# Expert stage of a mixture-of-experts layer: VectorE makes the gated values and the low part of the turned gated values one weight chunk sooner in its order

## The chip, the core and the metric

The kernel runs on one core of a Trainium2 chip. The metric is device time in microseconds (us) of one execution, lower is better. The core has five engines that run their own instruction streams and wait for each other through semaphores: TensorE (PE in the profile, its weight loads PEld), VectorE (DVE), ScalarE (ACT), GpSimd (POOL) and SyncE (SP, which issues most transfers).

## The reference

One layer with two parts: a token mixer (three head groups, input and output projection), then a hierarchical mixture of experts with 1024 tokens, 16 experts, two chosen per token. Only the second part is touched here. Each expert does this on its tokens `t` (1024 values each), with 512 hidden values:

```python
def expert_step(acc, inp):
    wg, wu, wd, cw = inp
    hidden = jax.nn.silu(t @ wg) * (t @ wu)
    return acc + cw[:, None].astype(t.dtype) * (hidden @ wd), None
```

`wg` and `wu` are 1024x512, `wd` is 512x1024, all float32. `hidden` is what this text calls the gated values.

## The kernel before, in words

The token rows are sorted by expert into 31 tiles of 128 rows. A tile belongs to one expert; the weights of a tile lie in one of two buffers (tiles of even and of odd number), and SyncE loads new ones (three transfers of 2 MB) only where the expert changes. Tile numbers here run from 0 to 30.

Every float32 operand is split into a high part (`hi`, a rounded copy) and a low part (`lo` = value - `hi`), and each product is made of three: hi x hi, hi x lo, lo x hi. The weights of a tile are split in 12 chunks of 128x1024 values: chunks 0 to 3 of the gate, 4 to 7 of the up weights, 8 to 11 of the down weights. ScalarE makes `w_hi` of each chunk (line 1392), VectorE makes `w_lo` (line 1894; 11 of 12), GpSimd one `w_lo` (line 2201). Both lie in a ring of 6 places (`RING`), so ScalarE may start a chunk only when TensorE is done with the chunk six before it.

The order in which all engines take the chunks is written out by hand:

```python
ORDER = ([(c, 0) for c in range(4, 8)] + [(0, 1), (1, 1)] + [(c, 0) for c in range(8, 12)]
         + [(2, 1), (3, 1)])
```

A pair is (chunk, 1 for the next tile). Its places are called p: p 0 to 3 are the up chunks of this tile, p 4 and 5 the first two gate chunks of the next tile, p 6 to 9 the down chunks of this tile, p 10 and 11 the last two gate chunks of the next. GpSimd makes the `w_lo` of p 3. The last tile has an order of its own (up, then down).

What TensorE does in one tile, in its order: it turns (transposes) the token rows of the next tile (line 998), makes p 0 to p 4, turns the gated values `hid` of this tile (line 1039, four transposes), makes p 5, then the down chunks p 6 to 9, then p 10 and 11. A chunk is six matmuls of 512 columns (lines 1009 to 1011 for gate and up; 1025, 1026 and 1030 for down). The first down chunk needs the turned gated values in both parts: `hidT_hi` by ScalarE (line 1421) before line 1025, `hidT_lo` by VectorE (line 1894) before line 1030.

What VectorE does in one tile, in its order: it scales the output rows `Y` of the tile before (lines 1915, 1916), makes the low part `XT_lo` of the next tile's turned rows (two instructions, which wait for ScalarE's `XT_hi`, line 1396), then `w_lo` of p 4 to 7, the gated values `hid` = `sil` x up product (line 1940, which waits for TensorE's last up matmul and ScalarE's silu `sil`), `w_lo` of p 8 and 9, `hidT_lo`, `w_lo` of p 10 and 11, and the `w_lo` of p 0 to 2 of the next tile. An engine takes its instructions in this order, whatever is ready.

Of the kernel before, what the change touches and what calls it, by code (L numbers as in the profile page):

```python
# [132 lines left out]
def build(nc, a, out):  # L133
# [23 lines left out]
    with ExitStack() as ctx:  # L157
# [1289 lines left out]
        def _(v):  # L1447
# [448 lines left out]
            def lo_chunk(i, s, p, c, nxt):  # L1896

                if by_pool(p):
                    return
                v.wait_ge(hi_up, CHUNKS * (2 * i + s) + AHEAD + p + 1)  # L1900
                less_hi(w_lo[:, place(p)], weights(c, 1 - s if nxt else s),
                        w_hi[:, place(p)]).then_inc(lo_dve, 1)

            def x_lo(j, s, half):
                v.wait_ge(x_hi_up, 2 * j + half + 1)
                flat = lambda ap: ap[:, 4 * half:4 * half + 4, :].rearrange("p k q -> p (k q)")
                less_hi(flat(XT_lo[s]), PS[:, half, :], flat(XT_hi[s])).then_inc(x_lo_up, 1)

            def y_tile(i, s, done):

                j = 2 * i + s
                v.wait_ge(chunk_mm, CHUNKS * j + done)
                if not isinstance(i, int) or i >= 1:
                    v.wait_ge(y_out[s], 16 * i)
                V.tensor_copy(row_out[:, s:s + 1], slot_row[:, bass.ds(j, 1)])
                V.scalar_tensor_tensor(Y[:, s, :], PS[:, 5:7, :].rearrange("p b e -> p (b e)"),
                                       slot_w[:, bass.ds(j, 1)], g2v, ALU.mult,
                                       ALU.mult).then_inc(y_up, 1)

            def hidden_lo(j):  # L1920
                v.wait_ge(hid_hi_up, j + 1)
                less_hi(hidT_lo[:].rearrange("p k q -> p (k q)"), PS[:, 4, :],
                        hidT_hi[:].rearrange("p k q -> p (k q)")).then_inc(hid_lo_up, 1)

            def expert(i, s, first, last):
                j = 2 * i + s
                if not first:
                    y_tile(i - 1 + s, 1 - s, DOWN_DONE)
                if not last:
                    for half in range(2):  # L1930
                        x_lo(j + 1, 1 - s, half)
                    rows_of(j, s, i)
                order = LAST_ORDER if last else ORDER
                for p in range(4, len(order)):
                    if p == (7 if last else 8):
                        v.wait_ge(chunk_mm, CHUNKS * j + UP_DONE)
                        v.wait_ge(sil_up, j + 1)
                        if not first:
                            v.wait_ge(hT_mm, j)
                        V.tensor_tensor(hid[:], PS[:, 3, :], sil[:], ALU.mult).then_inc(hid_up, 1)  # L1940
                    if p == 10:
                        hidden_lo(j)
                    lo_chunk(i, s, p, *order[p])
                if last:
                    hidden_lo(j)
                else:
                    for p in range(4):
                        lo_chunk(i + s, 1 - s, p, *ORDER[p])
# [3 lines left out]
            def rows_of(j, s, i):  # L1952


                v.wait_ge(xg_in[s], 16 * i + 16)
                V.tensor_copy(row_in[:, s:s + 1], slot_row[:, bass.ds(j + 2, 1)])                    .then_inc(row_in_up, 1)
# [7 lines left out]
            for p in range(4):  # L1964
                lo_chunk(0, 0, p, *ORDER[p])
            expert(0, 0, True, False)
            expert(0, 1, False, False)
            with v.Fori(1, TILES // 2) as i:
                for s in range(2):
                    expert(i, s, False, False)  # L1970
# [295 lines left out]
```

## Time and profile before

| what | value |
|---|---|
| median of three runs | 1372.61 us (1372.3 to 1375.31) |
| the profiled execution | 1373.22 us, span 1371.5 us |
| PE, DVE, ACT, POOL busy | 89%, 63%, 51%, 29% of the span |
| expert stage | about 740 to 1343 us of the span |

The span is the time from the first to the last instruction of the profiled execution. Start times in the rows below count from the start of the span. A matmul of 512 columns is shown as 0.39 us long, but matmuls are pipelined: in an unbroken row one starts every 0.227 us, so it is the starts that are compared.

### The profile page before, as it was taken

How to read it: one execution, taken by the hardware profiler on the slowest of the kernel's cores; microseconds unless marked ns; L12 is line 12 of the kernel's file. 1: busy time of each engine (PE TensorE's matmuls, PEld its weight loads, DVE VectorE, ACT ScalarE, POOL GpSimd, SP SyncE). 2: the span in 40 equal slices, each digit the busy share in tenths (PEclk: the TensorE clock that was granted, in tenths of full speed). 3: DMA queues.
4: the chain of work that ended last, by engine and by line, in shares of the span. 5: the costliest groups of instructions: out<-in, count | busy, mean ns of one | idle time of the engine just before them, and what ended most of it. 6: DMA issues, size and time to landing. Idle time of an engine off the chain costs nothing.

```text
span 1371.5 us, 17840 instructions
## 1 busy us (share of the span) xinstructions
PE 1226.5 (89%) x6132; PEld 958.0 (70%) x6132; DVE 870.6 (63%) x1199; ACT 697.4 (51%) x966; POOL 394.4 (29%) x361
## 2 busy tenths in 40 slices
PE   2799999999998899999963898999999999999980
PEld 2679887787776777645543677887777778877760
DVE  5498634454354565321125698888899888888962
ACT  5411244433332655401111676777778777777752
POOL 5400100212122910043321232443333444433323
PEclk9889999999999999999975999999999999999995
DMA  9836212222105160031114999897677273726327
GB/s 311 260 123 215 93 31 71 62 63 62 54 32 185 54 239 17 1 110 61 77 47 139 390 372 371 276 364 273 224 239 245 61 245 61 231 50 214 87 46 260
DMA packets 110261, 216.50 MB, mean 158 GB/s; under 512 B 5114, under 2 KB 49242, under 8 KB 110082
## 3 DMA queue, kind: packets, MB, share of 16 engines
q1 hardware_dynamic: 100052, 180.01, 37.1%
q0 software_dynamic: 9488, 33.20, 10.1%
q10 hardware_dynamic: 672, 2.62, 0.5%
q8 instruction: 32, 0.52, 0.2%
q14 instruction: 17, 0.14, 0.0%
HBM read 180.10 MB, written 35.72 MB: 157 GB/s over the span
## 4 chain that ended last, share of the span: by engine, by line
PE 62%; DVE 13%; DMA 10%; issue 8%; ACT 5%; POOL 1%; SPq 0%; DVEq 0%; ACTq 0%; POOLq 0%
PE PS L968 8%; PE PS L726 5%; DMA wg<-in_expert_w_gate 4%; PE PS L727 4%; PE PS L728 4%; PE PS L1030 4%; DVE w_lo L1894 4%; PE PS L1025 4%; PE PS L1026 4%; PE PS L888 3%; PE PS L863 3%; PE PS L1011 3%; PE PS L1009 3%; PE PS L1010 3%; PE PS L778 3%
## 5 line engine op out<-in xcount | busy, mean ns | idle before, releaser
L1009 PE MATMUL PS<-w_hi,XT_hi 128*128 128x512 f32 x496 | 200.9, 405 | 6.5 <-DVE w_lo L1894 5.1
L1011 PE MATMUL PS<-w_hi,XT_lo 128*128 128x512 f32 x496 | 195.7, 394 | 0.0
L1010 PE MATMUL PS<-w_lo,XT_hi 128*128 128x512 f32 x496 | 195.6, 394 | 0.0
L2201 POOL TENSOR_TENSOR w_lo<-wu,w_hi 128x1024 fp32r<-128x1024 f32 x31 | 74.4, 2401 | 362.9 <-ACT w_hi L1392 362.9
L1392 ACT ACTIVATE w_hi<-wu 128x1024 fp32r<-128x1024 f32 x124 | 131.6, 1063 | 49.9 <-PE PS L1030 41.4
L1894 DVE TENSOR_TENSOR w_lo<-wg,w_hi 128x1024 fp32r<-128x1024 f32 x124 | 145.9, 1218 | 11.4 <-ACT w_hi L1392 9.2
L1894 DVE TENSOR_TENSOR w_lo<-wd,w_hi 128x1024 fp32r<-128x1024 f32 x124 | 145.8, 1218 | 2.1 <-ACT w_hi L1392 2.1
L1392 ACT ACTIVATE w_hi<-wg 128x1024 fp32r<-128x1024 f32 x124 | 124.5, 1059 | 25.0 <-DMA wg<-in_expert_w_gate 24.4
L1392 ACT ACTIVATE w_hi<-wd 128x1024 fp32r<-128x1024 f32 x124 | 124.0, 1062 | 1.2
L1894 DVE TENSOR_TENSOR w_lo<-wu,w_hi 128x1024 fp32r<-128x1024 f32 x93 | 110.9, 1219 | 13.7 <-ACT w_hi L1392 10.1
L726 PE MATMUL PS<-hT_hi,w_t_hi 128*128 128x512 f32 x272 | 113.2, 416 | 2.9 <-DVE w_t_lo L1513 2.9
L1009 PEld LDWEIGHTS PS<-w_hi,XT_hi 128*128 128x128 f32 x496 | 94.3, 190 | 25.4 <-issue 3.6
L1011 PEld LDWEIGHTS PS<-w_hi,XT_lo 128*128 128x128 f32 x496 | 94.4, 190 | 20.4
L727 PE MATMUL PS<-hT_lo,w_t_hi 128*128 128x512 f32 x272 | 107.8, 396 | 0.0
L728 PE MATMUL PS<-hT_hi,w_t_lo 128*128 128x512 f32 x272 | 107.5, 395 | 0.0
L1010 PEld LDWEIGHTS PS<-w_lo,XT_hi 128*128 128x128 f32 x496 | 94.5, 191 | 17.9
L1025 PE MATMUL PS<-w_hi,hidT_hi 128*128 128x512 f32 x248 | 97.5, 393 | 0.7 <-ACT hidT_hi L1421 0.7
L1026 PE MATMUL PS<-w_lo,hidT_hi 128*128 128x512 f32 x248 | 97.3, 392 | 0.0
L968 PE MATMUL PS<-wo_a,PT 128*128 128x512 f32 x192 | 85.0, 592 | 0.0
L1030 PE MATMUL PS<-w_hi,hidT_lo 128*128 128x512 f32 x248 | 79.9, 403 | 0.0
L1894 DVE TENSOR_TENSOR XT_lo<-PS,XT_hi 128x512 fp32r<-128x512 f32 x62 | 40.0, 686 | 51.5 <-ACT XT_hi L1396 51.5
L2072 POOL TENSOR_TENSOR dk<-dk,PT 128x512 f32<-128x512 f32 x15 | 20.5, 1366 | 165.4 <-ACT dk L1205 97.9
(318 smaller groups left out, 2355.0 us busy)
## 6 DMA issues: line engine op xcount, KB each, us to landing
wg<-in_expert_w_gate SPq DMA_DIRECT2D x16, 2048.0 KB, 14.9
wu<-in_expert_w_up SPq DMA_DIRECT2D x16, 2048.0 KB, 14.1
wd<-in_expert_w_down SPq DMA_DIRECT2D x16, 2048.0 KB, 14.8
ada<-in_w_ada SPq DMA_DIRECT2D x16, 1024.0 KB, 5.4
w_t<-in_w_in SPq DMA_DIRECT2D x17, 512.0 KB, 4.2
ada_first<-in_w_ada SPq DMA_DIRECT2D x8, 1024.0 KB, 10.8
X<-in_x SPq DMA_DIRECT2D x1, 4096.0 KB, 21.7
acc_rows<-X SPq DMA_DIRECT2D x8, 512.0 KB, 2.6
```

The lines of the kernel that those rows point to most:

```text
L726: mm(o, hi[:, k, :], hT_hi[:, k, half], start=(k == 0), stop=False)
L727: mm(o, hi[:, k, :], hT_lo[:, k, half], start=False, stop=False)
L728: return mm(o, lo[:, k, :], hT_hi[:, k, half], start=False, stop=(k == K - 1))
L968: m = mm(PS[:, t % 2 * 2 + h, :], PT[:, k, tokens(t)], w[:, h * CH:(h + 1) * CH], start=(k == 3), stop=(k == 2))
L1009: mm(o, XT_hi[s][:, k, :], hi, start=(k == 0), stop=False)
L1010: mm(o, XT_hi[s][:, k, :], lo, start=False, stop=False)
L1011: m = mm(o, XT_lo[s][:, k, :], hi, start=False, stop=(k == K - 1))
L1025: mm(o, hidT_hi[:, k, :], w_hi[:, place(p), h, :], start=(k == 0), stop=False)
L1026: mm(o, hidT_hi[:, k, :], w_lo[:, place(p), h, :], start=False, stop=False)
L1030: m = mm(PS[:, 5 + h, :], hidT_lo[:, k, :], w_hi[:, place(p), h, :], start=False, stop=(k == FC - 1))
L1392: A(w_hi[:, place(p)], weights(c, s), ACT.Copy).then_inc(hi_up, 1)
L1894: return V.tensor_tensor(dst, src, hi.bitcast(F32), ALU.subtract)
```

## The change

In VectorE's order of a tile, the instruction that makes `hid` moves from before p 8 to before p 7, and the one that makes `hidT_lo` from before p 10 to before p 9. The last tile had `hid` before p 7 already and its `hidT_lo` at the end; it stays as it was. No instruction is added or removed, and no other engine's order is touched.

```diff
                 for p in range(4, len(order)):
-                    if p == (7 if last else 8):
+                    if p == 7:
                         v.wait_ge(chunk_mm, CHUNKS * j + UP_DONE)
                         v.wait_ge(sil_up, j + 1)
                         if not first:
                             v.wait_ge(hT_mm, j)
                         V.tensor_tensor(hid[:], PS[:, 3, :], sil[:], ALU.mult).then_inc(hid_up, 1)
-                    if p == 10:
+                    if p == 9:
                         hidden_lo(j)
                     lo_chunk(i, s, p, *order[p])
```

VectorE's order of tile 1 before (`wg`, `wu`, `wd` are gate, up and down weights; the names in brackets are the semaphores that an instruction waits for):

```order
 L1956 COPY row_in<-slot_row 128x1 [waits xg_in1]
 L1894 TENSOR_TENSOR w_lo<-wg,w_hi 128x1024 [waits hi_up] x2
 L1894 TENSOR_TENSOR w_lo<-wd,w_hi 128x1024 [waits hi_up] x2
 L1940 TENSOR_TENSOR hid<-PS,sil 128x512 [waits hT_mm,sil_up,chunk_mm]
 L1894 TENSOR_TENSOR w_lo<-wd,w_hi 128x1024 [waits hi_up] x2
 L1894 TENSOR_TENSOR hidT_lo<-PS,hidT_hi 128x512 [waits hid_hi_up]
 L1894 TENSOR_TENSOR w_lo<-wg,w_hi 128x1024 [waits hi_up] x2
 L1894 TENSOR_TENSOR w_lo<-wu,w_hi 128x1024 [waits hi_up] x3
```

And VectorE's order of the same tile in the changed kernel:

```order
 L1956 COPY row_in<-slot_row 128x1 [waits xg_in1]
 L1894 TENSOR_TENSOR w_lo<-wg,w_hi 128x1024 [waits hi_up] x2
 L1894 TENSOR_TENSOR w_lo<-wd,w_hi 128x1024 [waits hi_up]
 L1940 TENSOR_TENSOR hid<-PS,sil 128x512 [waits hT_mm,sil_up,chunk_mm]
 L1894 TENSOR_TENSOR w_lo<-wd,w_hi 128x1024 [waits hi_up] x2
 L1894 TENSOR_TENSOR hidT_lo<-PS,hidT_hi 128x512 [waits hid_hi_up]
 L1894 TENSOR_TENSOR w_lo<-wd,w_hi 128x1024 [waits hi_up]
 L1894 TENSOR_TENSOR w_lo<-wg,w_hi 128x1024 [waits hi_up] x2
 L1894 TENSOR_TENSOR w_lo<-wu,w_hi 128x1024 [waits hi_up] x3
```

One `w_lo` of a down chunk that stood before `hid` now stands behind it, and one that stood before `hidT_lo` stands behind that. Between the two there are two `w_lo` as before. All 30 tiles but the last change in this way.

## Rows read from the trace of the kernel before

**Rows 1.** Busy time per engine, clock and DMA, 22 tiles of the expert stage
```profile
889.86:1292.34 402.48, 398.85 (x1848) 320.75 (x1849) 362.30 (x397) 310.60 (x352) 155.21 (x110) 1.00 0.62 196
```

**Rows 2.** Waits of the same stretch: who for whom, total us, times, longest
```profile
DVE XT_lo L1894 <- ACT XT_hi L1396: 35.7, 22, 1.6
...
PEld PS L1039 <- DVE hid L1940: 13.5, 23, 0.6
PEld PS L1030 <- DVE hidT_lo L1894: 7.2, 22, 0.4
PE PS L1039 <- DVE hid L1940: 3.5, 21, 0.2
```

**Rows 3.** Timeline of one steady tile, PE and ACT: start, length, instruction, idle before
```profile
997.70 0.39 PE L1011 MATMUL PS<-w_hi,XT_lo 128*128 128x512 f32 x1
...
999.06 0.39 PE L1011 MATMUL PS<-w_hi,XT_lo 128*128 128x512 f32 x1
...
999.60 0.66 PE L1039 MATMUL PS<-ident,hid 128*128 128x128 f32 x4 [0.15 <-DVE hid L1940]
...
1000.29 0.60 ACT L1421 ACTIVATE hidT_hi<-PS 128x512 fp32r<-128x512 f32 x1 [1.10 <-PE PS L1039]
...
1001.49 0.39 PE L1025 MATMUL PS<-w_hi,hidT_hi 128*128 128x512 f32 x1
...
1002.18 0.39 PE L1026 MATMUL PS<-w_lo,hidT_hi 128*128 128x512 f32 x1
...
1002.47 0.73 PE L1030 MATMUL PS<-w_hi,hidT_lo 128*128 128x512 f32 x2
...
1003.04 0.39 PE L1025 MATMUL PS<-w_hi,hidT_hi 128*128 128x512 f32 x1
...
1004.41 0.39 PE L1025 MATMUL PS<-w_hi,hidT_hi 128*128 128x512 f32 x1
```

**Rows 4.** Timeline of the same tile, VectorE, and ScalarE's silu
```profile
996.59 2.36 DVE L1894 TENSOR_TENSOR w_lo<-wd,w_hi 128x1024 fp32r<-128x1024 f32 x2
998.86 0.68 DVE L1940 TENSOR_TENSOR hid<-PS,sil 128x512 f32<-128x512 f32 x1
999.46 2.35 DVE L1894 TENSOR_TENSOR w_lo<-wd,w_hi 128x1024 fp32r<-128x1024 f32 x2
1001.73 0.68 DVE L1894 TENSOR_TENSOR hidT_lo<-PS,hidT_hi 128x512 fp32r<-128x512 f32 x1
1002.33 2.35 DVE L1894 TENSOR_TENSOR w_lo<-wg,w_hi 128x1024 fp32r<-128x1024 f32 x2
...
1008.21 0.15 DVE L1915 COPY row_out<-slot_row 128x1 uint32 x1
...
1010.06 0.60 ACT L1404 ACTIVATE sil<-PS 128x512 f32<-128x512 f32 x1 [1.66 <-PE PS L1011]
...
1011.18 1.29 DVE L1894 TENSOR_TENSOR XT_lo<-PS,XT_hi 128x512 fp32r<-128x512 f32 x2 [1.63 <-ACT XT_hi L1396]
```

**Rows 5.** Timeline of the last tile, around its gated values
```profile
1326.14 0.39 PE L1011 MATMUL PS<-w_hi,XT_lo 128*128 128x512 f32 x1
1326.57 0.69 DVE L1940 TENSOR_TENSOR hid<-PS,sil 128x512 f32<-128x512 f32 x1 [0.37 <-PE PS L1011]
1328.01 0.60 ACT L1421 ACTIVATE hidT_hi<-PS 128x512 fp32r<-128x512 f32 x1 [2.49 <-PE PS L1039]
1328.63 0.69 DVE L1894 TENSOR_TENSOR hidT_lo<-PS,hidT_hi 128x512 fp32r<-128x512 f32 x1 [0.25 <-ACT hidT_hi L1421]
```

**Rows 6.** Timeline, tiles 0 to 5 and 28: gated values, TensorE, gate weights' arrival
```profile
775.09 0.66 PE L1039 MATMUL PS<-ident,hid 128*128 128x128 f32 x4 [1.02 <-DVE hid L1940]
812.10 0.66 PE L1039 MATMUL PS<-ident,hid 128*128 128x128 f32 x4 [0.58 <-DVE hid L1940]
845.49 2.01 ACT L1392 ACTIVATE w_hi<-wg 128x1024 fp32r<-128x1024 f32 x2 [1.76 <-DMA wg<-in_expert_w_gate]
851.88 0.66 PE L1039 MATMUL PS<-ident,hid 128*128 128x128 f32 x4 [2.07 <-DVE hid L1940]
865.18 2.02 ACT L1392 ACTIVATE w_hi<-wg 128x1024 fp32r<-128x1024 f32 x2
870.84 0.68 DVE L1940 TENSOR_TENSOR hid<-PS,sil 128x512 f32<-128x512 f32 x1
...
1291.60 0.68 DVE L1940 TENSOR_TENSOR hid<-PS,sil 128x512 f32<-128x512 f32 x1
```

**Rows 7.** Busy time, clock and DMA share of the stage's first part and end
```profile
825.00:845.00 20.00, 18.53 (x87) 14.91 (x87) 16.47 (x19) 14.12 (x16) 5.77 (x7) 1.00 1.04 373
845.00:865.00 20.00, 17.93 (x79) 14.48 (x78) 15.48 (x16) 13.91 (x16) 3.77 (x5) 0.91 1.04 374
```

**Rows 8.** Issue of the gate weights at 844.09 us, us to landing
```profile
wg<-in_expert_w_gate SPq DMA_DIRECT2D x1, 2048.0 KB, 20.9
```

## The prediction, made before the changed kernel ran

> **What bounds the kernel now.** I looked first at the busy time of the stretch that repeats, from TensorE's turn of the gated values in tile 6 to that in tile 28 [rows 1]. The columns are length, busy time of TensorE, its weight loads, VectorE, ScalarE and GpSimd, granted clock, DMA share, GB/s. TensorE is busy 398.85 of 402.48 us, at full clock, while VectorE is busy 362.30 us and the DMA share is 0.62. So TensorE is the bound of these 22 tiles, and only what makes it wait, or what it does, counts. Its few waits come next [rows 2]: for `hid` (line 1039) and, on its weight load, for `hidT_lo` (line 1030). Both are things that the change makes sooner. The listed idle, 3.5 us, is not the price: matmuls are shown 0.39 us long and start every 0.227, so 0.16 us of a stall hides behind the one before.
>
> I price the two stalls by starts in one tile [rows 3]. The last matmul of p 4 starts at 999.06; the first transpose could start 0.23 later, at 999.29, and starts at 999.60: 0.31 us. The idle listed is 0.15 here and 3.5 / 21 = 0.17 in the mean [rows 2], so the mean stall is **0.33 us**. The first down chunk goes from 1001.49 to 1003.04, 1.55 us; the next one, which waits for nothing, from 1003.04 to 1004.41, 1.37 us: **0.18 us**. Together 0.51 us in a tile of 18.29 us ((1291.60 - 870.84) / 23 tiles, [rows 6]).
>
> VectorE has room: in each tile it stands idle 1.63 us before `XT_lo`, for ScalarE, which waits for TensorE [rows 4], 35.7 us in 22 tiles [rows 2].
>
> **The change, step by step, in the tile of rows 3 and 4.** A `w_lo` takes 1.13 us in VectorE's row (996.59 to 998.86 for two).
>
> Step 1, `hid`. VectorE comes to it 1.13 us sooner, at 997.73 instead of 998.86. But it needs the last up matmul, which starts at 997.70. How long that takes to release `hid`, the last tile shows, where the order has `hid` at p 7 already: from 1326.14 to 1326.57, 0.43 us, with 0.37 us of idle [rows 5]. So `hid` starts at 998.13, with a **new wait of 0.40 us** on VectorE. From the start of `hid` to the first transpose it is 0.74 us (998.86 to 999.60), so TensorE could turn at 998.87. It gets there at 999.29. The first stall goes, with 0.42 us to spare.
>
> Step 2, what is queued behind the new wait. The `w_lo` of p 7 and p 8 stand behind `hid`, then `hidT_lo`. `hid` occupies 0.60 us, two `w_lo` 2.27 us: `hidT_lo` can start at 1001.00, where it stood at 1001.73. Its input `hidT_hi` starts 0.69 us behind the first transpose, at 999.98, and releases `hidT_lo` 0.62 us later (1328.01 to 1328.63, [rows 5]), at 1000.60: it is not late. From `hidT_lo` to line 1030 is 0.74 us again (1001.73 to 1002.47), so 1001.74. TensorE gets there 2.81 us behind its first transpose (999.60 to 1002.18, and 0.23), at 1002.10. The second stall goes too, with 0.36 us for the matmul and 0.13 us for its weight load, which runs one matmul ahead.
>
> Step 3, the chunks made later. The `w_lo` of p 7 is done at 999.87 (998.73 and 1.13), where before it was done at 998.86, that of p 9 at about 1002.8 where TensorE takes it at 1005. Nobody waits for either.
>
> Step 4, the rest of VectorE's tile. From 1001.00: `hidT_lo` 0.60, the `w_lo` of p 9 1.13, and the five that follow as before, 5.88 us (1002.33 to 1008.21). `Y` starts about 0.40 us later than it did, while `XT_hi` comes 0.49 us sooner (the 0.31 of this tile and the 0.18). The idle before `XT_lo` falls from 1.63 to about 0.74 us, and still ends by ScalarE's release. So VectorE doesn't become the bound, and the tile shrinks by 0.51 us to 17.78.
>
> VectorE takes its instructions in order, and the wait for the up product blocks every `w_lo` behind it; that speaks against the change, and the 0.40 us above is its price in this trace. The Trainium skill, TensorE: Matmul & The Clock Gate, section on the 16 sub-arrays, says the same of VectorE and ScalarE (strict FIFO), and that TensorE can pull a weight load ahead of running matmuls. By the second half of that rule the 0.18 us goes only if `hidT_lo` is there one matmul before line 1030, so the whole second stall hangs on the thin 0.13 us.
>
> Step 5, the first tiles. In tiles 0 to 5 the DMA share is 1.04 [rows 7], the transfers never rest, and ScalarE waits for the gate weights of the next tile (1.76 us in tile 4, [rows 6]). What tiles 0 to 3 gain is handed back there, since with full DMA the weights arrive no sooner. The weights taken at 865.18 in tile 5 were issued at 844.09 and landed 20.9 us later [rows 8], at 865.0: they bound tile 5 as well. What is left is the way from arrival to turn: VectorE is late with `hid` there, no wait for the up product adds to it, and one `w_lo` less stands in it. Tile 5 had a stall of 0.31 only, but TensorE comes to it early by what tile 4 gave (TensorE waited 2.07 us there, of which 1.13 goes). So the turn of tile 5 comes 1.13 us sooner, and no more. This is the term I know least. If the weights came sooner as their issue does, tiles 0 to 5 would keep at the turn 1.13 (tile 0, idle 1.02 and the hidden 0.16, of which one `w_lo` goes), 0.35, 0.74 (0.58 and 0.16), 1.13, 1.13 and 0.31 us [rows 6], and 0.18 each at line 1030: 5.9 us instead of 1.13 and 0.18. The clock could add to it: behind the wait of tile 4 the granted clock of the 20 us is 0.91 [rows 7], so some 1.8 us of it at less than full speed. If tile 5's arrival took it all, 0.
>
> **The sum.** 1.13 + 0.18 (tile 5's line 1030) + 24 tiles (6 to 29) x 0.51 = 13.6 us. Against the profiled execution: 1373.2 - 13.6 = 1359.6. The median of the runs before lies 0.6 us below the profiled one, so **1359.0 us**, 1.0% faster.
>
> **The rivals.**
> A. Only the first stall goes. The release of line 1030 has 0.13 us to spare for the weight load, less than the error of the chain of releases in steps 1 and 2. Then 1.13 + 24 x 0.33 = 9.1 us: 1363.5. For it: the thin margin; against it: `hidT_lo` comes 0.73 us sooner and the stall was 0.33 on the weight load, so even a miss of the margin gives most of it back.
> B. The first tiles keep their gain: 5.9 us, with 24 x 0.51 = 12.2 us together 18.1: 1354.5 (1352.7 with the clock's 1.8). For it: the waits for DMA are short, and a shorter wait in tile 4 may leave the clock up; against it: DMA share 1.04.
> C. The change does nothing measurable: the stall moves on within the tile, for example TensorE waits at the next chunk for a `w_lo`, or weights that arrive late eat all of it: 1372.6. Against it: steady tiles have margins over 2 us on each `w_lo` and 0.62 DMA share.
> D. Slower: VectorE becomes the bound. Without its idle time a tile costs it 18.29 - 1.63 = 16.66 us. With the new wait of 0.40 that is 17.06, below TensorE's 17.78. It decides from a new wait of 1.12 us on, and the kernel is slower than before from 1.63 us on. The longest that an engine waits for a product in this tile is ScalarE before `sil`, 1.66 us [rows 4]; with that, and the 0.25 us that the last tile shows before `hidT_lo` [rows 5], a tile takes 18.57 us, 24 x 0.28 = 6.7 us more: 1379.3. Against it: both waits are bounded by the rows of the last tile, 0.37 and 0.25.
>
> **How the numbers follow.** My forecast has 0.64, A 0.12, B 0.14, C 0.06, D 0.04. The forecast's own range is 1357 to 1361.5. The range for all reaches from B to beyond A: 1354.5 to 1364.5, leaving out most of C and D. 0.2% of this kernel, 2.7 us, is about what a measurement can tell from no change. Faster by more: 0.90; within: 0.06; slower: 0.04.
>
> **What would show it.** The distance of two `hid` in steady tiles falls from 18.29 to 17.78 (step 2 failing alone: 17.96). The waits of TensorE for `hid` and of its weight load for `hidT_lo` are gone in tiles 6 to 29. `hid` waits about 0.4 us for the last up matmul, and the idle before `XT_lo` is about 0.7 us. The turn of tile 5 comes about 1.1 us sooner than 871.6, tile 4's wait falls to about 1.1 us or splits. I would be wrong if a wait of TensorE at a `w_lo`, or of VectorE over 1.1 us at `hid`, shows in the steady tiles.

## The result, and the profile after

| | before | changed |
|---|---|---|
| median of four runs | 1373.96 us (1372.3 to 1375.69) | 1359.84 us (1358.16 to 1361.25) |
| profiled execution, span | 1373.22, 1371.5 us | 1358.16, 1356.3 us |

The ratio is 0.9893, 95% interval 0.9877 to 0.9909: 1.1% faster. The forecast was 1359.0 us, 13.6 us below the median of three runs that was known then (1372.61 us); between the medians of four runs it is 14.1 us.

The busy times from the turn of tile 6 to that of tile 28, which answer to [rows 1], in the same columns:

```profile
887.80:1277.94 390.14, 390.14 (x1850) 324.12 (x1849) 362.43 (x397) 310.70 (x352) 155.28 (x110) 1.00 0.63 202
```

The 22 tiles take 390.14 us, 17.73 each, where they took 402.48 (18.29 each). TensorE is busy all of it, still at full clock. VectorE's 362.4 us did not change. Who waited for whom in this stretch (answers to [rows 2]; total, times, longest):

```profile
ACT sil L1404 <- PE PS L1011: 36.5, 22, 1.7
ACT w_hi L1392 <- PE PS L1030: 25.6, 88, 0.3
DVE XT_lo L1894 <- ACT XT_hi L1396: 19.0, 22, 0.9
ACT hidT_hi L1421 <- PE PS L1039: 16.3, 22, 0.7
DVE hid L1940 <- PE PS L1011: 6.9, 22, 0.3
```

Both waits of TensorE are gone from the list; no row of PE or PEld is left. In their place VectorE waits for the up product (`hid`, 0.31 us a tile), and its idle before `XT_lo` fell from 35.7 to 19.0 us. One steady tile, which answers to [rows 3, 4]: start, length, instruction, idle before.

```profile
992.61 0.39 PE L1011 MATMUL PS<-w_hi,XT_lo 128*128 128x512 f32 x1
993.97 0.39 PE L1011 MATMUL PS<-w_hi,XT_lo 128*128 128x512 f32 x1
993.98 0.59 PEld L1039 LDWEIGHTS PS<-ident,hid 128*128 128x128 f32 x4
994.20 0.60 PE L1039 MATMUL PS<-ident,hid 128*128 128x128 f32 x4
994.56 0.48 PE L1009 MATMUL PS<-w_hi,XT_hi 128*128 128x512 f32 x1
...
996.73 0.39 PE L1026 MATMUL PS<-w_lo,hidT_hi 128*128 128x512 f32 x1
996.95 0.62 PE L1030 MATMUL PS<-w_hi,hidT_lo 128*128 128x512 f32 x2
...
993.04 0.69 DVE L1940 TENSOR_TENSOR hid<-PS,sil 128x512 f32<-128x512 f32 x1 [0.31 <-PE PS L1011]
995.91 0.68 DVE L1894 TENSOR_TENSOR hidT_lo<-PS,hidT_hi 128x512 fp32r<-128x512 f32 x1
...
999.92 3.49 DVE L1894 TENSOR_TENSOR w_lo<-wu,w_hi 128x1024 fp32r<-128x1024 f32 x3
1005.53 1.29 DVE L1894 TENSOR_TENSOR XT_lo<-PS,XT_hi 128x512 fp32r<-128x512 f32 x2 [0.86 <-ACT XT_hi L1396]
```

The first transpose (994.20) starts 0.23 us behind the last matmul of p 4 (993.97), as in an unbroken row, and line 1030 starts 0.22 behind line 1026. `hid` starts 0.43 us behind the start of the last up matmul (992.61), as the last tile had shown [rows 5]. The weight load of the transposes starts 0.22 us ahead of them (993.98), and the next chunk starts 0.36 us behind the first transpose (994.56). In the tile of [rows 3] the weight load waited for `hid` and started together with the transposes, and the next chunk came 0.41 us behind the first:

```profile
999.60 0.42 PEld L1039 LDWEIGHTS PS<-ident,hid 128*128 128x128 f32 x4 [0.57 <-DVE hid L1940]
...
1000.01 0.48 PE L1009 MATMUL PS<-w_hi,XT_hi 128*128 128x512 f32 x1
```

The first tiles, bound by transfers. The turn of tiles 4 and 5, the take-up of the gate weights in tile 5 (ScalarE's first `w_hi` made from them), and tile 5's first line 1030 (the first three rows answer to [rows 6]):

```profile
850.17 0.66 PE L1039 MATMUL PS<-ident,hid 128*128 128x128 f32 x4 [1.21 <-DVE hid L1940]
864.56 2.01 ACT L1392 ACTIVATE w_hi<-wg 128x1024 fp32r<-128x1024 f32 x2 [2.33 <-DMA wg<-in_expert_w_gate]
869.81 0.66 PE L1039 MATMUL PS<-ident,hid 128*128 128x128 f32 x4 [1.22 <-DVE hid L1940]
...
872.68 0.30 PEld L1030 LDWEIGHTS PS<-w_hi,hidT_lo 128*128 128x128 f32 x2 [0.35 <-DVE hidT_lo L1894]
```

ScalarE now waits 2.33 us for the weights of tile 5's take-up, where it had not waited: TensorE and ScalarE come earlier, the weights don't. From take-up to turn it is 5.25 us, where it was 6.40 (865.18 to 871.58): 1.15 us won. The weights came 0.62 us sooner, but this execution also began the stage 0.57 us sooner (the first gate weights are issued at 726.58 instead of 727.15). In tile 5 the stall at line 1030 did not go: `hid` is late there, `hidT_lo` stands 2.87 us behind it as everywhere, and the weight load waits 0.35 us (0.31 in the same place before).

The granted clock from 845 to 865 us, 0.91 before [rows 7], is 1.00 in the changed kernel. TensorE's wait in tile 4 had fallen from 2.07 to 1.21 us, but the higher clock gained no time by the turn of tile 5, since the weights that it waits for came no sooner.

The books of the two profiled executions: 0.57 us from ahead of the stage, 0.05 in the arrival, 1.15 at tile 5, and 13.5 us from the turn of tile 5 to that of the last tile (455.73 and 442.25 us) make 15.3; the spans differ by 15.2. The 0.57 us are chance: when the changed kernel ran once more, its profiled execution issued the first gate weights at 730.20.

### The profile page after: what moved, and what is told of

The parts are those of the page before. It is cut to its first block, busy times and chain, and to the rows that moved or that the text cites. A ratio compares the mean times of both kernels' runs of the same rounds, so it can differ in the third digit from the quotient of the medians.

```text
span 1356.3 us, 17840 instructions
## 1 busy us (share of the span) xinstructions
PE 1214.1 (90%) x6132; PEld 958.7 (71%) x6132; DVE 872.4 (64%) x1199; ACT 697.5 (51%) x966; POOL 394.0 (29%) x361
## 4 chain that ended last, share of the span: by engine, by line
PE 75%; DMA 11%; DVE 9%; ACT 2%; issue 2%; POOL 1%; SPq 1%; DVEq 0%; ACTq 0%; POOLq 0%
PE PS L968 8%; PE PS L1011 7%; PE PS L1010 7%; PE PS L1009 7%; PE PS L726 5%; DMA wg<-in_expert_w_gate 4%; PE PS L727 4%; PE PS L728 4%; PE PS L1025 4%; PE PS L1030 4%; PE PS L1026 4%; PE PS L888 3%; PE PS L863 3%; PE PS L778 3%; DVE ada_sum L1469 3%; DMA ada<-in_w_ada 2%
## 5 line engine op out<-in xcount | busy, mean ns | idle before, releaser
L2201 POOL TENSOR_TENSOR w_lo<-wu,w_hi 128x1024 fp32r<-128x1024 f32 x31 | 88.3, 2847 | 347.6 <-ACT w_hi L1392 347.6
L1894 DVE TENSOR_TENSOR w_lo<-wg,w_hi 128x1024 fp32r<-128x1024 f32 x124 | 146.1, 1221 | 17.2 <-ACT w_hi L1392 15.2
L1030 PE MATMUL PS<-w_hi,hidT_lo 128*128 128x512 f32 x248 | 76.9, 391 | 0.0
L968 PEld LDWEIGHTS PS<-wo_a,PT 128*128 128x128 f32 x192 | 35.9, 190 | 42.6 <-issue 42.6
```

The lines of the kernel that those rows point to most:

```text
L968: m = mm(PS[:, t % 2 * 2 + h, :], PT[:, k, tokens(t)], w[:, h * CH:(h + 1) * CH], start=(k == 3), stop=(k == 2))
L1030: m = mm(PS[:, 5 + h, :], hidT_lo[:, k, :], w_hi[:, place(p), h, :], start=False, stop=(k == FC - 1))
L1894: return V.tensor_tensor(dst, src, hi.bitcast(F32), ALU.subtract)
```

## The experiments

Eight kernels ran, four on one chip and four on another, with the kernel before beside them (median 1374.33 us beside the first four, 1374.42 us beside the others). In the table, only "the change again" is of the second group. The period is the mean distance of turns from tile 6 to tile 29 in each profile; it is 18.30 us in the kernel before (18.29 in the prediction) and 17.73 in the changed one.

| kernel | places of hid, hidT_lo | median us | ratio to before (95%) | period us |
|---|---|---|---|---|
| before | p 8, p 10 | 1374.3 | 1 | 18.30 |
| hid alone | p 7, p 10 | 1385.3 | 1.0084 (1.0064 to 1.0103) | 18.73 |
| hidT_lo alone | p 8, p 9 | 1369.8 | 0.9969 (0.9959 to 0.9980) | 18.10 |
| the change again | p 7, p 9 | 1358.3 | 0.9872 (0.9842 to 0.9901) | 17.73 |
| two sooner | p 6, p 8 | 1360.1 | 0.9892 (0.9864 to 0.9920) | 17.74 |
| three sooner | p 5, p 7 | 1372.0 | 0.9988 (0.9973 to 1.0002) | 18.23 |

**The change once more.**

> The changed kernel once more, beside the others on one chip. Steady period 17.73 us; 1359.8 us as before.

The period repeats, 17.73 us, and so does the list of waits. The median is 1358.3 us, 1.5 below the first, of executions from 1354.75 to 1362.07 us, and 16.1 us below the kernel before. The way from take-up to turn of tile 5 is 5.24 us again (868.82 to 874.06). Counted from the issue of the first gate weights (730.20), the turn of tile 5 comes 143.86 us later; it was 144.43 in the kernel before and 143.23 in the changed one. So ahead of the steady tiles the change gained 1.20 us in one execution and 0.57 in the other: the arrival of the weights varies by as much as the term itself.

**hid alone.** Are the two moves separate gains?

```diff
-                    if p == (7 if last else 8):
+                    if p == 7:
```

> Only hid moves (before p 7); hidT_lo stays before p 10, so three w_lo stand between the two. Theory (the two moves are one): hidT_lo starts 4.01 us behind hid instead of 2.87, line 1030 would be released 0.84 us after TensorE could start it, with its weight load not ahead about 0.95 us lost in each tile: period 17.73 + 0.95 = 18.68 us against 18.29 before, 1382 us, slower than before by 8 to 9 us. Rival (two separate stalls, each move gives its own): the stall at the turn goes and the one at line 1030 stays at 0.18: period 17.9, about 1364 us.

Measured: 10.9 us slower than before, period 18.73. TensorE's timeline at the first down chunk and VectorE's `hidT_lo` in this kernel:

```profile
1302.98 0.60 PE L1039 MATMUL PS<-ident,hid 128*128 128x128 f32 x4
...
1305.50 0.39 PE L1026 MATMUL PS<-w_lo,hidT_hi 128*128 128x512 f32 x1
1306.56 0.73 PE L1030 MATMUL PS<-w_hi,hidT_lo 128*128 128x512 f32 x2 [0.68 <-DVE hidT_lo L1894]
...
1305.83 0.68 DVE L1894 TENSOR_TENSOR hidT_lo<-PS,hidT_hi 128x512 fp32r<-128x512 f32 x1
```

The first stall is gone (no idle at 1302.98), but line 1030 starts 1.06 us behind line 1026 instead of 0.23: the first down chunk takes 2.32 us (1304.81 to 1307.13) where one without a wait takes 1.37, so the stall at line 1030 grew from 0.18 to 0.95 us, as expected. (The period grew by 1.00 us against the changed kernel.) With `hid` held by the up product, two `w_lo` fit between `hid` and `hidT_lo` without a wait of TensorE (the changed kernel), and the third is on its path. The rival of two separate stalls is out.

**hidT_lo alone.**

```diff
-                    if p == 10:
+                    if p == 9:
                         hidden_lo(j)
```

> Only hidT_lo moves (before p 9); hid stays before p 8, one w_lo between them. Theory: the turn keeps its stall (0.33 us), VectorE waits about 0.3 us before hidT_lo for hidT_hi, line 1030 is released 0.7 us before TensorE gets there: only the 0.18 us go, period 18.11 us, 4.5 us faster than before (1369.5). Rival (the new wait on VectorE costs what stands behind it): period 18.3 to 18.4, not faster than before.

Measured: period 18.10, 4.5 us faster. The new wait before `hidT_lo` is there, 0.25 us in each tile (5.4 us in 22 tiles, 900 to 1290 us), and costs nothing:

```profile
PEld PS L1039 <- DVE hid L1940: 12.9, 22, 0.6
DVE hidT_lo L1894 <- ACT hidT_hi L1421: 5.4, 22, 0.3
PE PS L1039 <- DVE hid L1940: 3.7, 22, 0.2
```

The stall at the turn stays, that at line 1030 has left the list. In the period the halves are +0.43 and -0.19 us a tile and the whole is -0.56 (before rounding); in the medians +10.9 and -4.5 us against -14.1 and -16.1. They don't add up.

**Two and three chunks sooner.** How far does it go, and does the wait at `hid` ever make VectorE the bound? (Each place is given for two sooner and for three sooner; the comments are not in the code.)

```diff
-                    if p == (7 if last else 8):
+                    if p == (7 if last else 6):            # two sooner
+                    if p == (7 if last else 5):            # three sooner
...
-                    if p == 10:
+                    if p == 8:                             # two sooner
+                    if p == 7 and not last:                # three sooner
```

> hid before p 6, hidT_lo before p 8: one chunk sooner still than the changed kernel. Theory (VectorE has 1.17 us of idle per tile, which only changes its place): the wait of hid for the up product grows from 0.31 to about 1.17 us, the idle before XT_lo falls from 0.86 to 0, TensorE's period stays 17.73 us; tile 5, bound by the arrival of gate weights, turns 1.1 us sooner, so 1.1 us less than the changed kernel, 1358.7. Rival (VectorE becomes the bound by the blocked order): wait 0.31 + 1.13 = 1.44 us on top of 16.56 of work is 18.0 us a tile, 1366 us.

> hid before p 5, hidT_lo before p 7. Theory (now a w_lo that TensorE needs next is late): the w_lo of p 5 is released 1.9 us behind the start of hid, TensorE wants it 1.5 us behind: 0.35 to 0.5 us lost at the start of p 5 in each tile, period 18.1 to 18.2 us, 24 x 0.45 = 11 us more than the changed kernel less 2 us at tile 5: about 1369. Rival (any earlier place is as good): period 17.73, 1357.6.

VectorE's timeline, two sooner, with the one `w_lo` of GpSimd and ScalarE's `w_hi` of the down chunks:

```profile
1287.82 3.49 DVE L1894 TENSOR_TENSOR w_lo<-wu,w_hi 128x1024 fp32r<-128x1024 f32 x3
...
1291.29 1.28 DVE L1916 SCALAR_TENSOR_TENSOR Y<-PS,slot_w,mod 128x1024 f32<-128x1024 f32 x1
1292.48 1.29 DVE L1894 TENSOR_TENSOR XT_lo<-PS,XT_hi 128x512 fp32r<-128x512 f32 x2
1293.67 0.15 DVE L1956 COPY row_in<-slot_row 128x1 uint32 x1
1293.73 2.36 DVE L1894 TENSOR_TENSOR w_lo<-wg,w_hi 128x1024 fp32r<-128x1024 f32 x2
1297.54 0.69 DVE L1940 TENSOR_TENSOR hid<-PS,sil 128x512 f32<-128x512 f32 x1 [1.45 <-PE PS L1011]
...
1289.59 3.98 POOL L2201 TENSOR_TENSOR w_lo<-wu,w_hi 128x1024 fp32r<-128x1024 f32 x1 [9.51 <-ACT w_hi L1392]
...
1294.52 4.08 ACT L1392 ACTIVATE w_hi<-wd 128x1024 fp32r<-128x1024 f32 x4
```

The wait at `hid` is 1.45 us, the one before `XT_lo` is gone, and the period is 17.74: idle time has only changed its place. The wait is 0.28 us longer than expected and has the length that the rival had (1.44), but the 18.0 us of the rival did not come: VectorE lost less between instructions where it didn't wait. From the start of `row_in` to that of the next `w_lo` it is 0.06 us here and 0.23 in the kernel before, and from `Y` to `XT_lo` 1.19 us here and 1.28 there without the idle. At tile 5 the turn came 4.11 us behind the take-up of the weights (868.01 to 872.12) instead of 5.25, the 1.1 us expected. The median, 1360.1 us (1357.07 to 1363.01), was expected at 1358.7; a difference of 1.1 us can't be told from the changed kernel in it.

Three sooner, the gain is lost. TensorE's timeline and VectorE's:

```profile
1290.62 0.60 PE L1039 MATMUL PS<-ident,hid 128*128 128x128 f32 x4
1291.33 0.19 PEld L1009 LDWEIGHTS PS<-w_hi,XT_hi 128*128 128x128 f32 x1 [0.35 <-DVE w_lo L1894]
1291.33 0.50 PE L1009 MATMUL PS<-w_hi,XT_hi 128*128 128x512 f32 x1
...
1290.06 1.22 DVE L1894 TENSOR_TENSOR w_lo<-wg,w_hi 128x1024 fp32r<-128x1024 f32 x1
```

The first matmul of p 5 starts 0.71 us behind the first transpose, not 0.36, since its `w_lo` starts only behind `hid`: 0.35 us. A `w_lo` of the down chunks is late as well (the weight load of line 1025 waits for one, 5.5 us in 22 tiles), and together 0.50 us a tile are lost: 18.23. I had expected 18.1 to 18.2 and 1369 us, with the wait at p 5 alone; the median is 1372.0.

**No transfers in the first tiles.** The kernel before and the changed one, both with the weights of tiles 0 and 1 loaded and no others; the later tiles compute with what lies in the buffers.

```diff
                 step(V.tensor_tensor(t_new[:, 1:TILES], t_exp[:, 1:TILES], t_exp[:, 0:TILES - 1],
-                                 ALU.not_equal))
+                                 ALU.is_lt))
```

> The kernel before, with the weights of tiles 0 and 1 loaded and no others (each later tile computes with what lies in its buffer). Takes the transfers away that hand the first tiles' gain back. Tiles 2 to 5 then have the steady period: 78.2 - 4 x 18.29 = 5.0 us less than the kernel before, 1368.9.

> The changed kernel, with the weights of tiles 0 and 1 alone loaded. Theory (late weights handed back what tiles 1 to 4 gained): 7.0 us less than the changed kernel, 1352.8; 16 to 17 us faster than the kernel before without loads, where the two differ by 14 with loads. Rival (the first tiles had nothing to gain): the difference stays at 14 us.

Measured: 1370.49 us (ratio to the full kernel before 0.9968, 0.9955 to 0.9980), 1.6 us above what was expected, and 1352.43 us (0.9834, 0.9807 to 0.9862), 0.4 below. They differ by 18.1 us, where the theory had 16 to 17 and the rival 14. The spans of the profiled executions differ by 20.2 us. In these, 2.6 us lie between the turns of tiles 0 and 1 (20.59 and 18.02 us), where the granted clock from 775 to 785 us is 0.59 in the first and 0.92 in the second; I leave that out and compare tiles 1 to 5; what the medians show beyond 16 to 17 us stays open. Starts of `hid` in tile 1 and tile 5, first of the kernel before without loads, then the changed one without loads:

```profile
797.74 0.68 DVE L1940 TENSOR_TENSOR hid<-PS,sil 128x512 f32<-128x512 f32 x1
870.90 0.68 DVE L1940 TENSOR_TENSOR hid<-PS,sil 128x512 f32<-128x512 f32 x1
```

```profile
793.32 0.69 DVE L1940 TENSOR_TENSOR hid<-PS,sil 128x512 f32<-128x512 f32 x1 [0.32 <-PE PS L1011]
864.25 0.69 DVE L1940 TENSOR_TENSOR hid<-PS,sil 128x512 f32<-128x512 f32 x1 [0.32 <-PE PS L1011]
```

The four tiles take 73.16 and 70.93 us: 2.23 won, 4 x 0.56. With transfers the turns of these tiles are 78.19 and 77.92 us apart (793.39 to 871.58 and 791.89 to 869.81): 0.27 won; in the second execution of the changed kernel they are 77.65 us apart, 0.54 won. So the late weights do hand back some 1.7 to 2 us of what tiles 1 to 4 gain, as step 5 had it.

**GpSimd's chunk at p 1.** GpSimd's `w_lo` takes 2.83 us in the changed kernel and took 2.39 before:

```profile
1002.83 2.83 POOL L2201 TENSOR_TENSOR w_lo<-wu,w_hi 128x1024 fp32r<-128x1024 f32 x1 [10.37 <-ACT w_hi L1392]
```

```diff
-POOL_CHUNKS = (3,)
+POOL_CHUNKS = (1,)
```

> The changed kernel with GpSimd's chunk at p 1 instead of p 3, so that its w_lo runs while VectorE makes w_lo without a break. GpSimd's w_lo grew from 2.39 to 2.83 us in the changed kernel, where it starts 0.49 us before VectorE's last w_lo ends. Theory 1 (one waits for the other's whole instruction): GpSimd's w_lo reads 2.4 to 3.6 us, and a w_lo of VectorE beside it takes up to 2.4 us longer; VectorE has 1.17 us of idle in a tile, so the period grows by up to 1.2 us. Theory 2 (both slow each other in proportion): GpSimd's w_lo about 4.2 us, VectorE's w_lo unchanged at 1.22, time as the changed kernel.

Measured: 1377.85 us, ratio 1.0019 (1.0001 to 1.0037), period 18.40. VectorE's and GpSimd's timeline:

```profile
1301.32 5.69 DVE L1894 TENSOR_TENSOR w_lo<-wu,w_hi 128x1024 fp32r<-128x1024 f32 x3
1306.93 0.14 DVE L1915 COPY row_out<-slot_row 128x1 uint32 x1
1306.99 1.27 DVE L1916 SCALAR_TENSOR_TENSOR Y<-PS,slot_w,mod 128x1024 f32<-128x1024 f32 x1
1308.18 1.27 DVE L1894 TENSOR_TENSOR XT_lo<-PS,XT_hi 128x512 fp32r<-128x512 f32 x2
...
1301.34 3.45 POOL L2201 TENSOR_TENSOR w_lo<-wu,w_hi 128x1024 fp32r<-128x1024 f32 x1 [7.08 <-ACT w_hi L1392]
```

Three `w_lo` of VectorE take 5.69 us instead of 3.49, 2.20 more, and GpSimd's takes 3.45, 1.06 more than 2.39: each stood still for about one instruction of the other. That is theory 1; in theory 2 VectorE's would have kept their length. The kernel with two sooner looks like theory 2 at first sight: there GpSimd's `w_lo` takes 3.98 us and VectorE's three keep their 3.49. But it starts at 1289.59, VectorE's three are done 1.63 us later (1291.22, where `row_out` starts), and it is 1.59 us longer than 2.39: it stood still for all of that time, and nothing was shared. VectorE has no idle left in the tile, TensorE waits for `hid` again, and the kernel shows what rival D would have looked like: with VectorE as the bound, the whole gain is lost.

## Why the prediction was right, and which of its steps were off

- **What bounds, and the two stalls.** The stalls of 0.33 and 0.18 us were priced by starts. Both went. The period fell by 0.56 us, not 0.51: with `hid` early, TensorE loads the transposes' weights ahead, and from the first transpose to the next chunk it is 0.36 us (994.20 to 994.56) instead of 0.41. I had taken the turn's own length as fixed. In tile 5 of the changed kernel, where `hid` is late and the weight load waits for it, it is 0.41 us still (869.81 to 870.22). Over 24 tiles the 0.05 us make 1.2 us.
- **Step 1, the new wait.** `hid` is released 0.43 us behind the last up matmul, as read from the last tile. By starts `hid` is held up by 0.40 us, as forecast (its `w_lo` starts at 991.50, so VectorE could come to it 1.13 us later, at 992.63, and it starts at 993.04); the listed wait is 0.31, since a `w_lo` is shown 0.09 us longer than the 1.13 that it occupies.
- **Step 2, the order behind it.** `hidT_lo` came 2.87 us behind `hid`, in time for the weight load of line 1030 too (rival A is out). That this step needs the second move was in its sum, but I had not said that the first alone would lose time; the run of `hid` alone shows it.
- **Step 3.** No `w_lo` was waited for. The run with three sooner shows where that ends.
- **Step 4, VectorE's room.** The idle before `XT_lo` fell to 0.86 us, not 0.74. The last three `w_lo` of a tile took 3.40 us start to start (999.92 to 1003.32) instead of the 5.88 - 2.27 = 3.61 that I had carried over: VectorE had waited a little there for ScalarE's `w_hi`, which the length of a group of three hid. With these 0.21 us, less the 0.05 by which the tile shrank more, my 0.74 would have been 0.90. Rival D is out for this change. The run of GpSimd at p 1 shows it: 2.20 us more of VectorE used up its idle time, and the period is 18.40.
- **Step 5, the first tiles.** From the take-up of the gate weights to the turn of tile 5, 1.15 us were won, where 1.13 were forecast, and tiles 1 to 4 kept 0.27 us. That tile 5 is the place to count from held by chance in the kernel before: the weights landed at 865.0, and ScalarE, with no wait listed, came at 865.18 by itself. Two terms went otherwise. The 0.18 us of tile 5's line 1030 were not gained: where `hid` is late, `hidT_lo` is late behind it. And the arrival of the weights, taken as fixed, came 0.05 us sooner in one execution and 0.59 later in the other, counted from the first issue (137.98 and 138.62 us, 138.03 in the kernel before). Rival B is out, and the runs without loads show what it would have been in tiles 1 to 4: 2.23 us. Its clock did stay up (1.00 instead of 0.91), and what that gave was handed back as well. (The idle at the turn of tiles 1 and 3, which [rows 6] doesn't show, is 0.19 and 1.47 us in the kernel before. A mean granted clock of 0.91 over 20 us is 1.8 us of lost work, which between 2.4 and 1.2 GHz means 3.6 us at the lower level, not 1.8.)
- **The sum.** 13.6 us forecast, 14.1 between the medians, 14.7 in the profiled executions without the 0.57 us ahead of the stage, 14.1 in the second one counted in the same way (0.57 and 13.5). The 1.1 us between the sum and the first profile are the 0.05 us a tile of the first point, less the 0.18 of tile 5. That the median came within 0.8 us of the forecast is in part luck: the two profiled executions of the changed kernel lie 3.9 us apart (1358.16 and 1362.07), and its two medians are 14.1 and 16.1 us below the kernel before.

On the rule of the Trainium skill that went with step 2 (TensorE: Matmul & The Clock Gate, section on the 16 sub-arrays): the trace agrees with both halves. The `w_lo` behind `hid` did not pass it in the wait of 1.45 us (two sooner), though ScalarE had made its `w_hi` by about 1295.6, 1.9 us before `hid` started, and TensorE's weight load of the turn ran 0.22 us ahead of the first transpose (993.98 and 994.20).

## What to carry to other kernels

Where a saturated engine waits for another one that has idle time elsewhere, move the awaited instruction forward in the second engine's order until its own input holds it back; idle time there only changes its place, as long as there is some. Further forward gains nothing and at last costs, when something that the saturated engine needs sooner stands behind the wait. Move all links of such a chain together: once the first is held by its input, what stands between it and the next link comes onto the path, and moving `hid` alone was slower than moving nothing. Behind a stretch that is bound by transfers count only the way from the last late arrival, since what is gained earlier is handed back. All this is shown for one kernel.

## What the runs showed of the hardware that I had not expected

A `w_lo` of GpSimd and one of VectorE, both with two inputs in SBUF, don't run side by side: with both started at 1301.3 us, GpSimd's took 3.45 instead of 2.39 us and VectorE's three 5.69 instead of 3.49. In the changed kernel GpSimd's starts 0.49 us before VectorE is done with its last `w_lo` (1002.83 and 1003.32) and takes 0.44 us more. The Trainium skill, SBUF — State Buffer, section Who interferes with whom, says that a VectorE instruction with two SBUF inputs contends with a GpSimd one that reads SBUF, and calls the ports that they share an exclusive lock. The traces agree: of the 0.49 us beside VectorE in the changed kernel GpSimd lost 0.44, and with two sooner 1.59 of 1.63, so the one that waits makes next to no headway while the other runs.

Who waits differs. In the run with GpSimd at p 1 both lost time. With two sooner GpSimd's `w_lo` started in the middle of VectorE's second of three (at 1.13 us a piece), and it waited for that one and for the third as well (1.59 us more), while VectorE lost nothing; with three sooner it waited 2.23 us (4.62 instead of 2.39 us). What decides it the runs don't show. VectorE's `Y` and `XT_lo`, which have one input in PSUM, kept their 1.28 and 1.29 us beside GpSimd's `w_lo` (two sooner, 1291.29 to 1293.57).
